# mLSTM sample states with the value index on partitions: row products by one-hot matmuls, q·C by VectorE

### What does this kernel compute?

```python
C_new = decay * C + w_s * outer(k, v)          # decay, w_s: one number per sample and head
n_new = decay * n + w_s * k
num = past_w * (q @ C) + s * v                 # s = (q . k) * w_s, q scaled by 256 ** -0.5
den = past_w * (q . n) + s
h = num / max(abs(den), exp(-m))
```

### What was edited?

The states are stored transposed, with the value index on partitions. The row that has to be spread over all partitions is then no longer v but q and w_s·k. A new job `qk` transposes the 8 columns of q and of `kd` (w_s·k) to rows with four transposes, ACT writes their fp32r high part to `qk_rows` rows 0 to 7, and DVE the low part to rows 32 to 39. A new job `kq` per sample is one fp32r product of 512 columns whose weights are one column of `sel2` (ones in rows b and 32 + b, zero elsewhere) broadcast over 128 columns: it adds high and low part and gives both rows on every partition. `Bt` and `em` take the same path with `fm_rows`. ACT scales the state as before, now at the `kq` job of each sample. DVE's `sample_state` adds v times the `kd` row (two operations) and then forms q·C_new by two multiply-and-add-up operations. The new n gives the denominator by a small job `dn`. There are six state buffers, not four. The ring of POOL's transfers is set to 8192 bytes per partition.

```diff
-        [("sm", h, 0), ("V", h, 0), ("V", h, 1)],
-        [("S", h, c) for c in range(CH)],
-        [("em", h, 0), ("den", h, 0), ("num", h, 0), ("num", h, 1)],
-        [("sm", h, 1), ("V", h, 2), ("V", h, 3), ("C", h, 0), ("C", h, 1)],
+        [("qk", h, 0), ("dn", h, 0)],
+        [("S", h, c) for c in range(CH)] + [("kq", h, 0), ("kq", h, 1)],
+        [("em", h, 0), ("den", h, 0), ("num", h, 0), ("num", h, 1), ("kq", h, 2), ("kq", h, 3)],
+        [("C", h, 0), ("C", h, 1)] + [("kq", h, b) for b in range(4, NB)],
...
-                if n >= 4:
-                    pool.wait_ge(c_out[n % 4], 16 * (n // 4))
+                if n >= STATES:
+                    pool.wait_ge(c_out[n % STATES], 16 * (n // STATES))
...
-                wait_taken(pool, JOB["V", n // NB, n % NB // 2])
+                wait_taken(pool, JOB["kq", n // NB, n % NB])
...
-                    ins = nc.tensor.matmul(out[:, 0:NP_], sel[:, h, :], row_f[:, 0:NP_], start=True, stop=True)
+                    pe.wait_ge(fm_ready, 2)
+                    ins = nc.tensor.matmul(out[:, 0:NP_], sel2[:, h:h + 1].broadcast_to([P, P]), fm_rows[:, 0, :],
+                                           start=True, stop=True)
...
+                elif kind == "qk":
+
+                    pe.wait_ge(prod_ready, 2 * h + 1)
+                    for n, src in ((0, sm[:, 0, :, :]), (DT, kd[:, :, :])):
+                        for dt in range(DT):
+                            ins = nc.tensor.transpose(out[0:NB, (n + dt) * P:(n + dt + 1) * P], src[:, dt, :],
+                                                      ident[:, :])
+                elif kind == "dn":
+
+                    pe.wait_ge(prod_ready, 2 * h + 2)
+                    for dt in range(DT):
+                        ins = nc.tensor.matmul(out[:, 0:NB], ones[:, :], prod[:, dt, :],
+                                               start=dt == 0, stop=dt == DT - 1)
+                elif kind == "kq":
+
+                    wait_taken(pe, JOB["qk", h, 0])
+                    ins = nc.tensor.matmul(out[:, 0:2 * HD], sel2[:, b:b + 1].broadcast_to([P, P]), qk_rows[:, :],
+                                           start=True, stop=True)
...
+                    A(qk_rows[0:NB, :], src[0:NB, :], ACT.Copy).then_inc(qk_hi, 1)
+                elif kind == "kq":
+
+                    n = h * NB + b
+                    if n == 0:
+                        wait_taken(act, JOB["srow", 0, 0])
+                    act.wait_ge(c_in[n % STATES], 16 * (n // STATES + 1))
+                    A(cst_c[:, n % STATES, :, :], cst_c[:, n % STATES, :, :], ACT.Identity,
+                      scale=rsb[:, h, 1, b:b + 1]).then_inc(c_scaled, 1)
...
+            def sample_state(h, b, src, free):
+
+                n = h * NB + b
+                state = cst_c[:, n % STATES, :, :]
+                q_row, kd_row = src[:, 0:HD], src[:, HD:2 * HD]
+                dve.wait_ge(c_scaled, n + 1)
+                V.scalar_tensor_tensor(state[:, 0, :], kd_row, sm[:, 2, 0, b:b + 1], state[:, 0, :], ALU.mult, ALU.add)
+                link(V.scalar_tensor_tensor(state[:, 1, :], kd_row, sm[:, 2, 1, b:b + 1], state[:, 1, :],
+                                            ALU.mult, ALU.add))
+                link(V.tensor_tensor_reduce(kd_row, state[:, 0, :], q_row, 1.0, 0.0, ALU.mult, ALU.add,
+                                            sres[:, 0, b:b + 1]))
+                V.tensor_tensor_reduce(kd_row, state[:, 1, :], q_row, 1.0, 0.0, ALU.mult, ALU.add,
+                                       sres[:, 1, b:b + 1]).then_inc(free, 1)
```

More of the change, by code:

```diff
@@ L202, in build @@
         w_l = [sb(f"w_l{i}", [P, KT * P], F32R) for i in range(RING)]
-        cst_c = sb("cst_c", [P, 4, DT, HD])
+        cst_c = sb("cst_c", [P, STATES, DT, HD])
+        qk_rows = sb("qk_rows", [P, 2 * HD], F32R)
+        fm_rows = sb("fm_rows", [P, 2, NP_], F32R)
+        sel2 = sb("sel2", [P, NB], F32R)
         cs_stack = ExitStack()
@@ L338, in build @@
         vw_ready = sem("vw_ready")
-        c_in = [sem(f"c_in{i}") for i in range(4)]
+        fm_hi = sem("fm_hi")
+        fm_ready = sem("fm_ready")
+        qk_hi = sem("qk_hi")
+        c_in = [sem(f"c_in{i}") for i in range(STATES)]
         c_scaled = sem("c_scaled")
-        c_out = [sem(f"c_out{i}") for i in range(4)]
+        c_out = [sem(f"c_out{i}") for i in range(STATES)]
         cp_out = sem("cp_out")
@@ L415, in _ @@
                                     base=0, pattern=[[1, P]], channel_multiplier=-1).then_inc(const_ready, 1)
[L416 to L418 removed]
             nc.gpsimd.memset(ones[:, :], 1.0).then_inc(const_ready, 1)
             nc.gpsimd.memset(eps_t[:, :], EPS).then_inc(const_ready, 1)
+            pool.wait_ge(const_ready, 2)
+            nc.gpsimd.tensor_tensor(sel2[:, :], ident[:, 0:NB], ident[:, 32:32 + NB], ALU.add).then_inc(const_ready, 1)
+            nc.gpsimd.memset(qk_rows[:, :].bitcast(F32), 0.0).then_inc(const_ready, 1)
+            nc.gpsimd.memset(fm_rows[:, :, :].bitcast(F32), 0.0).then_inc(const_ready, 1)
             pool.dma_start(cw[:, :, :], conv_w).then_inc(rg_in, 16)
@@ L470, in _ @@
             pool.wait_ge(cp_out, 16 * HEADS * DT)
-            for i in range(4):
-                pool.wait_ge(c_out[i], 16 * (HEADS * NB // 4))
+            for i in range(STATES):
+                pool.wait_ge(c_out[i], 16 * len(range(i, HEADS * NB, STATES)))
         @block.tensor
@@ L665, in small_job @@
                                                start=c == 0, stop=c == CH - 1)
[L666 to L692, removed]
@@ L909, in small_job @@
                     take(key, cst[:, b, :], src[:, 0:HD + 1], ACT.Copy)
-                elif kind == "sm":
-                    act.wait_ge(job_done, computed(m))
[L913 to L916, removed]
+                elif kind == "aT":
+                    act.wait_ge(rows_ready, 1)
+                    A(fm_rows[0:HEADS, 0, :], row_f[:, 0:NP_], ACT.Copy).then_inc(fm_hi, 1)
+                    A(fm_rows[0:HEADS, 1, :], row_m[:, 0:NP_], ACT.Copy).then_inc(fm_hi, 1)
+                elif kind == "qk":
+                    act.wait_ge(job_done, computed(m))
+                    A(qk_rows[0:NB, :], src[0:NB, :], ACT.Copy).then_inc(qk_hi, 1)
[6 more added lines that the diff above has]
+                      scale=rsb[:, h, 1, b:b + 1]).then_inc(c_scaled, 1)
             for i, (what, j) in enumerate(MIX):
@@ new lines, in sample_products, with sample_denominator @@
+                dve.wait_ge(states_ready, h + 1)
+                V.tensor_tensor(prod[:, :, :], sm[:, 0, :, :], stn[:, h, :, :], ALU.mult).then_inc(prod_ready, 1)
+            def sample_denominator(h, src, free):
+                den, other = s8[:, 0, :], s8[:, 1, :]
+                V.tensor_scalar(den, src[:, 0:NB], QSCALE, None, ALU.mult).then_inc(free, 1)
+                wait_taken(dve, JOB["dn", h, 0])
+                link(V.scalar_tensor_tensor(other, den, -1.0, rsb[:, h, 2, :], ALU.mult, ALU.max))
+                link(V.tensor_tensor(den, den, other, ALU.max))
+                link(V.reciprocal(den, den))
@@ L1349, in small_job @@
                                   ).then_inc(free, 1)
+                    for n, row in ((0, row_f), (1, row_m)):
+                        dve.wait_ge(fm_hi, n + 1)
+                        V.tensor_tensor(fm_rows[32:32 + HEADS, n, :], row[:, 0:NP_], fm_rows[0:HEADS, n, :],
+                                        ALU.subtract).then_inc(fm_ready, 1)
                 elif kind == "srow":
```

98 lines of the change are left out of this document (40 added, 58 removed).

### Where does the old version spend its time?

How to read it: one execution, slowest core, us unless ns; L and a number is a source line. 1 busy time by engine, 2 the same in 40 slices (tenths; PEclk the granted TensorE clock), 3 DMA queues, 4 the chain that set the end, 5 groups by cost and what they waited for, 6 DMA issues and landing times.

```text
span 1583.7 us, 29961 instructions
## 1 busy us (share of the span) xinstructions
PE 1500.8 (95%) x12324; PEld 1459.7 (92%) x12324; DVE 718.6 (45%) x1142; ACT 572.7 (36%) x778; POOL 98.7 (6%) x117
## 2 busy tenths in 40 slices
PE   4699999999999888899999999999989999999996
PEld 4699999999999878899999898899989999999996
DVE  4645444545333757754353535444454333333233
ACT  5544444444222465523333333422233333332221
POOL 1000000000000222340011110110000000000000
PEclk9799999999999899999999999999989999999998
DMA  7455555554332311233334333422322322332331
GB/s 245 132 160 163 168 150 170 159 167 155 88 95 90 123 55 54 60 95 104 102 104 115 107 102 100 125 89 93 94 67 80 97 91 91 93 93 84 91 91 54
DMA packets 49589, 174.04 MB, mean 110 GB/s; under 512 B 6609, under 2 KB 6673, under 8 KB 49137
## 3 DMA queue, kind: packets, MB, share of 16 engines
q1 hardware_dynamic: 43200, 151.68, 31.9%
q0 software_dynamic: 6032, 19.25, 3.8%
q10 hardware_dynamic: 288, 2.13, 0.4%
HBM read 161.28 MB, written 11.75 MB: 109 GB/s over the span
## 4 chain that ended last, share of the span: by engine, by line
PE 86%; DVE 8%; ACT 2%; DMA 2%; issue 2%; DVEq 0%; SPq 0%; ACTq 0%
PE big L490 73%; DMA raw<-w_ada 2%; PE bank L680 2%; PE bank L508 2%; PE bank L658 2%; PE bank L690 1%; PE bank L650 1%; DVE w_l L1009 1%; PE bank L664 1%; DVE tb L1059 1%; DVE xn_l L1080 1%; PE bank L622 1%; DVE ma L1238 1%; ACT w_h L735 1%; PE bank L532 0%
## 5 line engine op out<-in xcount | busy, mean ns | idle before, releaser
L490 PE MATMUL big<-xn_h,w_h 128*128 128x260 f32 x2320 | 479.6, 288 | 16.6 <-DVE xn_l L1080 11.3
L1009 DVE TENSOR_TENSOR w_l<-raw,w_h 128x1024 fp32r<-128x1024 f32 (+2 forms) x268 | 317.0, 1186 | 387.5 <-ACT w_h L735 385.4
L490 PE MATMUL big<-xn_h,w_l 128*128 128x260 f32 x2320 | 470.3, 284 | 0.0
L490 PE MATMUL big<-xn_l,w_h 128*128 128x260 f32 x2320 | 470.0, 284 | 0.0
L735 ACT ACTIVATE w_h<-raw 128x1024 fp32r<-128x1024 f32 (+2 forms) x289 | 294.2, 1022 | 271.1 <-PE big L490 250.8
L490 PEld LDWEIGHTS big<-xn_h,w_h 128*128 128x128 f32 x2320 | 362.0, 191 | 24.6 <-issue 18.2
L490 PEld LDWEIGHTS big<-xn_h,w_l 128*128 128x128 f32 x2320 | 360.9, 190 | 0.0
L490 PEld LDWEIGHTS big<-xn_l,w_h 128*128 128x128 f32 x2320 | 360.9, 190 | 0.0
L490 PE MATMUL big<-hid_h,w_h 128*128 128x260 f32 x704 | 142.2, 283 | 0.0
L490 PE MATMUL big<-hid_h,w_l 128*128 128x260 f32 x704 | 141.5, 282 | 0.0
L490 PE MATMUL big<-hid_l,w_h 128*128 128x260 f32 x704 | 141.5, 282 | 0.0
(11 more groups left out here) (256 smaller groups left out, 1452.7 us busy)
## 6 DMA issues: line engine op xcount, KB each, us to landing
raw<-ff_in SPq DMA_DIRECT2D x88, 512.0 KB, 3.7
raw<-w_mix SPq DMA_DIRECT2D x81, 512.0 KB, 3.7
raw<-w_ada SPq DMA_DIRECT2D x72, 512.0 KB, 3.9
raw<-ff_out SPq DMA_DIRECT2D x32, 512.0 KB, 3.5
cst_c<-st_C POOLq DMA_DIRECT2D x32, 256.0 KB, 4.1
o_Cs<-cst_c POOLq DMA_DIRECT2D x32, 256.0 KB, 3.3
raw<-ff_out SPq DMA_DIRECT2D x16, 384.0 KB, 3.2
x<-xT ACTq DMA_DIRECT2D x2, 1040.0 KB, 7.5
```

The lines of the kernel that those rows point to most:

```text
L490: ins = nc.tensor.matmul(out[:, hf, 0:HALF], a[:, w], b[:, k0 + i, hf * HALF:(hf + 1) * HALF], start=first and i == 0 and s == 0, stop=las ...
L1009: V.tensor_tensor(w_l[c % RING][:, from_:width], raw[:, c % RING, from_:width], w_h[c % RING][:, from_:width], ALU.subtract).then_inc(w_lo ...
```

### What were the times without the change?

| | |
|---|---|
| three runs | 1586.05, 1586.51, 1592.57 us (median 1586.51) |
| span of the profiled execution | 1583.7 us |
| its own time | not printed; its span lies 2.8 us under the median |
| busy PE, DVE, ACT, POOL | 95%, 45%, 36%, 6% of the span |
| TensorE's granted clock, mean | 0.964 of full speed (2.4 GHz) |
| heads of the mixer (groups 1 to 6, four heads) | from 754 to 1046 us |

### What happened to the run time?

New time over old: 0.9612, so faster.

The changed kernel takes 1525.28 us (median of four runs, 1524.76 to 1526.65) against 1586.8 us: 0.9612 of the time, with an interval of 0.9596 to 0.9628. The forecast was 1532.5, its range 1527 to 1548. The change makes the kernel faster by 61.5 us, some 7 more than forecast, and 1.7 beyond the low end of the range.

What follows compares the result with a forecast made beforehand. PE was taken to bound the kernel: 62.4 + 6.4 - 13.5 = 55.3 us less, minus 1.5 for DVE, gives 54; the span 1583.7 becomes about 1530, plus 2.8 for the median: 1532.5 us, range 1527 to 1548.

Steps and rivals of the forecast that it cites:

- The bound, and the clock: PE is full from 660 to 1160 us; its granted clock falls to 0.71 to 0.87 in groups 3 and 6.
- Rival 1: The clock still falls in group 3, costing 7 to 13 us over four heads: 1540 to 1546; chance 7%.
- the clock rule: Skill's rule that transposes don't count as busy, so added `qk` would lower PE's clock: 41 to 47 us less, not 54.
- What leaves PE, 62.4: In groups 3 and 6 of four heads, `sm`, `V` and the clock they cost are worth 62.4 us.
- `Bt` and `em`, 6.4: Four products each on PE, 1.05 us in f32, 0.25 in one fp32r pass: 6.4 us less.
- `qk` and `dn`, 1.36 a head: Work added to PE: four f32 transposes priced like `kT`'s, 0.96 us, and two products, 0.40, per head.
- `kq`, 2.0 a head: Work added to PE: eight fp32r products of 512 columns at 0.25 us each per head.
- Rival 2: Broadcast weights are dear in fp32r on PE: 7.6 us more, 1540; chance 5%.
- DVE, s about 2.3, with 1.5 us of reserve: DVE's price per sample, s, is covered, nearly stalling PE behind group 6; 1.5 us added over four heads.
- 3.1 + 4s: Group 6: time from `C`'s end on PE until DVE finishes four samples, output and split; PE wants it at 12.8.
- rival 3: DVE is late in group 6 at the scan's pace, s = 3.1: 8 us over the reserve, 1541; 13% for 1541 to 1578.
- Rival 5: PE's gain is given back behind the heads, the next stage waiting for ACT or DVE: 1560 to 1586; chance 4%.

Runs made afterwards that it cites:

- e2_no_qC: The kernel before with q·C left out, one product of 16 columns staying in each job: 1543.71 us, ratio 0.9733.
- e3_V_wide: The kernel before with each `V` as one f32 product of 512 columns instead of four of 128: 1587.87 us, ratio 1.0008.
- e9_spread_f32: The changed kernel with `Bt` and `em` put back to one f32 product each over 4 partitions: 1531.83 us, ratio 0.9659.
- e8_qk_five: The changed kernel with the four transposes of `qk` issued five times over in each head: 1530.68 us, ratio 0.9658.
- e4_ttr_twice: The changed kernel with every multiply-and-add-up operation issued twice: 1533.78 us, ratio 0.9663.
- e7_four_states: The changed kernel with four state buffers instead of six: 1524.83 us, ratio 0.9605.
- e6_kq_f32: The changed kernel with the `kq` products in f32 (two passes) instead of fp32r: 1546.53 us, ratio 0.9748.

### What the prediction had right, and the step that failed

- **The bound, and the clock.** Right. PE was full through the heads and still is, and the clock is 1.00 now. The prediction named three kinds of product ahead of the slow clock, of 1, 8 and 128 columns; e2_no_qC and e3_V_wide leave the first alone. Rival 1 fell, and the clock rule beside it is not borne out by any run here.
- **What leaves PE, 62.4.** Right. e2_no_qC took 42.9 away and left eight products in, some 0.22 each in group 3 and 0.14 in group 6, so q·C and its clock are 44.3; `V` takes 1.78 or 1.79 us in each group 3 and 1.86 or 1.87 in each group 6, 14.6, and four sums at 0.81 are 3.2, together 62.2.
- **`Bt` and `em`, 6.4.** Mis-sized: 8.19 by e9_spread_f32. The step took the product's own time and left out what it did to the jobs beside it.
- **`qk` and `dn`, 1.36 a head.** Mis-sized: 0.81. I read the row of `kT` as four transposes at two records each. It is two jobs of four, eight transposes at one record each, and the remark ahead of the prediction that f32 rows count two passes doesn't hold for transposes. At 0.11 four cost 0.44, as e8_qk_five shows. That is 2.2 us in four heads against the 1.9 that the range's low end had for "`qk` at half price".
- **`kq`, 2.0 a head.** Nearly right. Rows give 0.55 + 0.55 + 1.17 (4.46 less `C`'s 3.29) = 2.27. Some 0.16 of it comes back in the chunks behind groups 4 and 5, which now follow an fp32r product: 5.73 us instead of 5.81 behind `num`, and of the 0.15 between 5.92 and 5.77 behind `S` the half that isn't `em`'s. That leaves 2.1, 0.4 too little in four heads. Rival 2 fell: broadcast weights cost 0.27 to 0.29 a product, not 0.44.
- **DVE, s about 2.3, with 1.5 us of reserve.** The place and the threshold were right: e4_ttr_twice meets the wait to 0.02 us, and in the changed kernel the split ends 10.20 us behind `C` (993.84 - 983.64), where 3.1 + 4s gives 10.22. The price was too high: s is 1.78. The operation and its read cost 0.52 a pair start to start, where I had 0.48 + 0.17 and a wait on top: the operation that the trace didn't have takes 0.35 from start to start, less than the update's 0.40 that I had as the lower end. So rival 3 fell, and the reserve of 1.5 was not needed. The Trainium skill, "VectorE: DVE Perf Modes", section "The TRN2 errata — SBUF-src ops pay a fixed extra latency per instruction", has (N + 151) / 0.96 ns for the f32 addition of two tensors, which makes an estimate of 424 for 256 columns. The row of the new operation, with one operand in PSUM, has 429.
- **Behind the heads.** Rival 5 fell: from the norm's sums to the end it is 408.80 us against 408.22.

The balance: the span was worked out as 1583.7 - 53.8 = 1529.9 and is 1523.1. Of the 6.8 us, 2.2 are `qk` and `dn`, 1.8 `Bt` and `em`, 1.5 the reserve, and 0.95 lies outside the heads (their start 1.5 earlier, the part behind 0.6 longer, no more than executions differ); `kq` took 0.4 back. The 0.7 that is left lies in the chunks behind group 6, which now follow an fp32r product instead of `C`: three take 17.30 and 17.31 us instead of 17.46 in heads 0 and 1, one 5.78 instead of 5.92 in head 2, and from there to the norm's sums it is 129.49 instead of 129.77 in head 3, 0.73 in all. The median lies 2.2 over the span instead of 2.8. **The step that failed** is the sum of the small jobs' prices on PE: `qk` and `dn` at 1.36 a head where they took 0.81, `Bt` and `em` at 6.4 us where they gave 8.19, and nothing for the chunks that follow a changed job; with it the 1.5 us of reserve for DVE that nothing used. The mechanism held. The low end had 1.9 for `qk`, 2 for the small jobs' starts and the 1.5, and nearly held all this; it had nothing for the 1.5 us (0.95 and 0.6) by which the span outside the heads, and the median above the span, differ from one execution to the next, and so it was too near.

None of these runs is faster than the changed kernel by more than they scatter; e7_four_states equals it with two buffers fewer.

### What carries over to other kernels?

Products of one column were dear twice here: by themselves (3.58 us for 32 records) and by the clock that fell during or right behind them in six of eight places and slowed the products that followed. Row broadcasts by one-hot fp32r products plus VectorE work that has cover are the better place for them, as long as the longest run of that work stays under the time that PE needs to reach the next tile VectorE owes it; worked out beforehand, that wait came out within 0.02 us here. When a small job is priced, count its neighbours too, and count the instructions behind a row before dividing by them.

### What did the hardware show that I had not expected?

- An f32 transpose of 128 columns is one record and 0.11 us; an f32 product of 128 columns is two records and 0.22 (eight `V` in 1.78). The Trainium skill, "TensorE: Matmul & The Clock Gate", section "Terms", has a transpose mode that is four times faster for FP32; here it is twice.
- An f32 product of 512 columns cost 1.02 us more than the fp32r one over 4 partitions (8.19 in 8, e9_spread_f32), and 0.61 more over 128 partitions with broadcast weights (19.6 in 32, e6_kq_f32), both at 1.00. Why the smaller one is dearer was not tried.
- A chunk of fp32r products is longer behind an f32 job: 5.88 us behind the f32 `Bt` and 5.72 behind the fp32r one, 6.14 behind two f32 `kq` and 5.77 behind two fp32r ones.
- The clock fell in the middle of a stretch in which PE was busy throughout, and not each time that the same products ran.
